# Streaming encoder trunk on one core: the mixer's work dealt out in another order, the per-layer embedding product first, the tail reordered

### What does this kernel compute?

```python
    h = _rmsnorm(x, norm_mix)
    proj = h @ w_in                       # q, fz, inp, g, u_a, u_b, 512 columns each
    f = lb_h + (1.0 - lb_h) * jax.nn.sigmoid(heads(fz))
    o, s_new = _hgrn2_scan(heads(q), jnp.log(f), 1.0 - f, heads(inp), s0, chunk)
    o = _rmsnorm(o, hgrn_norm).astype(x.dtype) * jax.nn.silu(g)
    u = u_a * jax.nn.sigmoid(u_b)
    c = depthwise_causal_conv(u, conv_w, width=31) + conv_b
    c = jax.nn.silu(_layernorm(c, conv_ln_g, conv_ln_b))
    x = x + jnp.concatenate([o, c], axis=-1) @ w_out
    x = x + _moe(_rmsnorm(x, norm_ffn))   # top 4 of 32 experts, 1024 -> 2 x 1024 -> 1024
    x = x + jax.nn.sigmoid(_rmsnorm(x, norm_ple) @ w_ple_gate) * (pe @ w_ple)
    return _rmsnorm(x, norm_final)
```

### What does the change do?

- The convolution's input u is made chunk by chunk, its two projections alternating, so taps are placed among the levels.
- From level 2 on, each level's q and k products cover only the half of the frames that is used, and both are on VectorE (before, q whole on VectorE, k whole on GpSimd).
- The scan takes four chunks at a time: four state updates in one group of matmuls on four row tiles of TensorE, and the outputs likewise; all states are kept.
- The per-layer embedding product and all first halves of the output projection stand ahead of the convolution's normalisation. VectorE's preparations for the router and the experts, with their wait for four output transfers, stand behind it.
- In the tail block 0 is combined and turned first, the gate goes over blocks 0, 2, 1, and block 1 ends in halves.

```diff
-                    ("lev_done", NLEV), ("mixc_ready", H), ("out_mm", 6), ("out_mm", 6), ("pl_mm", 6)]
+                    ("o_mm", NB), ("mixc_ready", H), ("out_mm", 6), ("out_mm", 6), ("pl_mm", 6)]
...
-            for l in range(NLEV):
-                columns(2 + l // 4, [l % 4])
-                level(l)
...
+            columns(2, [0])
+            columns(3, [0])
+            level(0)
+            columns(2, [1])
+            level(1)
+            columns(3, [1])
+            level(2)
+            columns(2, [2])
+            level(3)
+            columns(3, [2])
+            columns(2, [3])
+            level(4)
+            columns(3, [3])
...
+            rows_of(4, 0)
+            level(5)
+            rows_of(4, 1)
+            pe.wait_ge(S["lev_done"], NLEV)
+            turn_keys(0)
+            turn_keys(1)
+            rows_of(4, 2)
+            turn_keys(2)
...
-            def update(i):
-                b, j = divmod(i, 4)
-                if i >= 2:
-                    pe.wait_ge(S["st_ready"], i - 1)
+            chunks_of = (range(0, 4), range(4, 8), range(8, 9))
+
+            def updates(b):
+
                 for h in range(H):
-                    t = mm(ps[:, 1 + i % 2, h * KD:(h + 1) * KD],
-                           KdT[j * CH:(j + 1) * CH, b, h * KD:(h + 1) * KD],
-                           v[j * CH:(j + 1) * CH, b, h * KD:(h + 1) * KD], start=True, stop=True)
+                    for i in chunks_of[b]:
+                        j = i % 4
+                        t = mm(ps[:, UP_BANK[j], h * KD:(h + 1) * KD],
+                               KdT[j * CH:(j + 1) * CH, b, h * KD:(h + 1) * KD],
+                               v[j * CH:(j + 1) * CH, b, h * KD:(h + 1) * KD], start=True, stop=True,
+                               tile_position=(j * CH, 0), skip_group_check=True)
...
+            updates(0)
+            pe.wait_ge(full[5], 16)
+            rows_of(5, 0)
+            pe.wait_ge(S["st_ready"], 4)
+            updates(1)
             outputs(0)
-
-            pe.wait_ge(full[5], 16)
-            wg = slot(5).rearrange("p (c n) -> p c n", c=DC)
-            for i in range(1, NCH):
-                if i in (1, 3, 5):
-                    b = i // 2
-                    bank = free_bank(19 + b)
-                    row_block(hT, wg, b, bank, range(DC), DC - 1).then_inc(S["proj_mm"], 1)
-                if i + 1 < NCH:
-                    update(i + 1)
-                outputs(i)
+            rows_of(5, 1)
+            pe.wait_ge(S["st_ready"], 5)
+            updates(2)
+            pe.wait_ge(S["st_ready"], 7)
+            outputs(1)
+            rows_of(5, 2)
+            pe.wait_ge(S["st_ready"], 8)
+            outputs(2)
...
+            out_first(0)
+            turn_outputs(2)
+            out_first(1)
+            out_first(2)
...
+            for i in range(6):
+                per_layer(i)
...
+            pe.wait_ge(S["pl_ready"], 5)
...
-            for i in PL_ORDER[:4]:
-                per_layer(i)
...
-            per_layer(4)
-            pe.wait_ge(S["pl_ready"][3], 1)
-            per_layer(5)
...
+            last_combine(0)
+            last_combine(2)
+            turn_last(0)
+            last_combine(1)
+            pe.wait_ge(S["h3_ready"], 2)
+            pe.wait_ge(S["gate_in0"], 16)
+            gate_block(0, 0)
+            turn_last(1)
+            turn_last(2)
+            pe.wait_ge(S["gate_in1"], 16)
+            gate_block(0, 1)
+            pe.wait_ge(S["h3_ready"], 6)
+            for b in GATE_ORDER[1:]:
                 for n in range(2):
-                    if b == 0:
-                        pe.wait_ge(S[f"gate_in{n}"], 16)
-                    row_block(h3T, (gate0, gate1)[n], b, PG_BANK[2 * b + n], range(DC), DC - 1
-                              ).then_inc(S["pg_mm"], 1)
+                    gate_block(b, n)
...
+            act.wait_ge(S["gated"], NB)
+            for i in range(6):
+                per_layer(i)
...
-            for i in PL_ORDER[:4]:
-                per_layer(i)
...
+            gate_rows(2, 0)
+            gate_rows(2, 1)
+            square_last(X2[:, 2, :], ss[:, 2:3], 4, 1)
+            root_last(2, 2)
+            gate_rows(1, 0)
+            square_last(X2[:, 1, 0:W], ss[:, 1:2], 5, 2)
+            gate_rows(1, 1)
+
+            fn(lb_m[:, 0:1], lb_m[:, 0:1], ACT.Sqrt)
+            square_last(X2[:, 1, W:D], ss_half, 6, 3)
+            root_last(1, 3)
             act.wait_ge(S["last_rstd"], 1)
-            act.wait_ge(S["y_scaled"], 2)
-            fn(sg[:, 1, :], sg[:, 1, :], ACT.Copy, scale=rstd[:, 1:2]).then_inc(S["y_ready1"], 1)
...
-                nc.gpsimd.tensor_tensor(lk, kf, lev, ALU.mult).then_inc(S["lev_k"], 1)
...
+                if l == 1:
+                    V.tensor_tensor(lq, qf, lev, ALU.mult).then_inc(S["lev_q"], 1)
+                    V.tensor_tensor(lk, kf, lev, ALU.mult).then_inc(S["lev_k"], 1)
+                    return
+
+                m = HALVES[l - 1]
+                q_out, k_out, q_in, k_in, e = (x.rearrange("p (i t) -> p i t", t=2 * m) for x in (lq, lk, qf, kf, lev))
+                V.tensor_tensor(q_out[:, :, m:2 * m], q_in[:, :, m:2 * m], e[:, :, m:2 * m], ALU.mult
+                                ).then_inc(S["lev_q"], 1)
+                V.tensor_tensor(k_out[:, :, 0:m], k_in[:, :, 0:m], e[:, :, 0:m], ALU.mult).then_inc(S["lev_k"], 1)
...
+            level_q(1)
+            exponents(2)
             dve.wait_ge(S["pt_ready"], 1)
-            dve.wait_ge(S["u_ready"], H)
-            taps_done = {}
-
-            def taps(lo, hi):
-                convolve(V, own, range(H), range(lo, hi), U, cacc, par, taps_done, S["conv_ready"])
+            product(0)
+            masked(0)
+            taps(8, 1)
+            level_q(2)
+            exponents(3)
+            masked(1)
+            product(1)
+            taps(2, 2)
+            level_q(3)
+            exponents(4)
+            masked(2)
+            taps(2, 2)
+            level_q(4)
+            exponents(5)
+            masked(3)
+            product(2)
+            taps(9, 3)
+            level_q(5)
+            masked(4)
+            taps(2, 3)
+            product(3)
+            taps(16)
+            masked(5)
...
-            at_tap = 14
-            taps(0, at_tap)
-            for i in range(NCH - 1):
+            taps(22)
+            for i in range(4):
                 state(i)
-                more = (2, 4, 1, 3, 1, 2, 1, 1)[i]
-                taps(at_tap, at_tap + more)
-                at_tap += more
-                if i in (3, 5, 7):
-                    gate(i // 2 - 1)
+                taps(1)
+            taps(3)
+            gate(0)
+            for i in range(4, 8):
+                state(i)
+                taps(2)
             gated(0)
+            taps(2)
+            gate(1)
             state(NCH - 1)
+            over_root(0)
             gated(1)
-            over_root(0)
+            taps(2)
+            gate(2)
+            outputs_gain(0)
             over_root(1)
-            taps(at_tap, CW - 1)
-            outputs_gain(0)
+            taps(2)
+            gated(2)
             outputs_gain(1)
-            gated(2)
-            taps(CW - 1, CW)
+            taps(2)
             over_root(2)
-
-            dve.wait_ge(S["wr_in"], 16)
-            wrc = wr.rearrange("p (c e) -> p c e", c=DC)
-            V.tensor_tensor(wrc, wrc, by_token(R_FFN, DC, E), ALU.mult).then_inc(S["wr_ready"], 1)
-            dve.wait_ge(S["out_done"], 64)
-
-            V.memset(gw[E:2 * E, :], 0.0)
-            V.memset(gw[2 * E:P, :], 0.0).then_inc(S["gw_zero"], 1)
-            V.memset(ybuf[E:2 * E, :], 0.0).then_inc(S["y_ev"], 1)
-            V.memset(ybuf[2 * E:P, :], 0.0).then_inc(S["y_ev"], 1)
+            taps(6)
+            outputs_gain(2)
+            taps(CW * H - sum(taps_made))
 
             cv = cacc[:, :, 0:T]
...
                                 ).then_inc(S["mixc_ready"], 1)
+
+            dve.wait_ge(S["wr_in"], 16)
+            wrc = wr.rearrange("p (c e) -> p c e", c=DC)
+            V.tensor_tensor(wrc, wrc, by_token(R_FFN, DC, E), ALU.mult).then_inc(S["wr_ready"], 1)
+            dve.wait_ge(S["out_done"], 64)
+
+            V.memset(gw[E:2 * E, :], 0.0)
+            V.memset(gw[2 * E:P, :], 0.0).then_inc(S["gw_zero"], 1)
+            V.memset(ybuf[E:2 * E, :], 0.0).then_inc(S["y_ev"], 1)
+            V.memset(ybuf[2 * E:P, :], 0.0).then_inc(S["y_ev"], 1)
 
```

More of the change, by code:

```diff
@@ L98, in link, with convolve @@
         self.engine.wait_ge(self.semaphore, self.inc(ins))
[L101 to L124, removed]
+def convolve(V, own, cc, w, U, out, par, done, ready):
+    tap = par[:, R_END + w * H + cc:R_END + w * H + cc + 1]
+    if w:
+        own.engine.wait_ge(own.semaphore, done[cc])
+    if w == 0:
+        ins = V.tensor_scalar(out[:, cc, :], U[:, cc, 0:CV], tap, par[:, R_CB + cc:R_CB + cc + 1],
+                              ALU.mult, ALU.add)
+    elif w < CW - 1:
```

(287 more changed lines are left out.)

76 lines of the change are left out of this document (27 added, 49 removed).

### What did one profiled run look like?

One profiled execution on the slowest core, in us unless ns is written; L12 is line 12 of the kernel. 1 busy time (PEld: TensorE's weight loads), 2 busy tenths in 40 slices (PEclk: granted clock), 3 DMA queues, 4 the chain that ended last, 5 costly groups with the idle time before them and its releaser, 6 DMA issues.

```text
span 1206.5 us, 14631 instructions
## 1 busy us (share of the span) xinstructions
PE 1121.1 (93%) x5855; PEld 464.2 (38%) x5872; DVE 386.6 (32%) x834; ACT 233.4 (19%) x375; POOL 43.2 (4%) x23
## 2 busy tenths in 40 slices
PE   6999989999999999999989898989899999999976
PEld 5775655433333333333323232323233333333333
DVE  4668985521312212121303030303031212222134
ACT  3531124512021111111120202020211110101024
POOL 1550000100000000000000000000000000000000
PEclk9999979999999999999999999999999999999988
DMA  9913124599999999999999999999999999999921
GB/s 285 372 39 140 70 97 146 202 394 429 427 428 430 429 427 429 429 428 429 429 428 429 430 428 427 430 429 428 429 428 428 429 429 428 429 430 428 416 84 40
DMA packets 44172, 430.78 MB, mean 357 GB/s; under 512 B 4861, under 2 KB 9045, under 8 KB 19471
## 3 DMA queue, kind: packets, MB, share of 16 engines
q1 hardware_dynamic: 40856, 428.83, 85.3%
q10 hardware_dynamic: 3287, 1.54, 0.5%
HBM read 428.53 MB, written 1.83 MB: 357 GB/s over the span
## 4 chain that ended last, share of the span: by engine, by line
PE 58%; DMA 30%; DVE 7%; ACT 2%; issue 1%; ACTq 0%; SPq 0%; DVEq 0%
PE ps L797 28%; DMA ring<-in_w_gate_up 27%; PE ps L816 6%; PE ps L491 5%; PE ps L757 5%; PE ps L501 4%; DVE arena L113 4%; PE ps L721 3%; DMA ring<-in_w_down 3%; PE ps L731 2%; PE ps L525 1%; PE ps L723 1%; PE ps L806 1%; DVE arena L1378 1%; DMA acc<-in_x_prompt 0%
## 5 line engine op out<-in xcount | busy, mean ns | idle before, releaser
L797 PE MATMUL ps<-ring,arena 128*64 128x512 f32 x1536 | 349.8, 598 | 13.4 <-DMA ring<-in_w_gate_up 13.4
L816 PE MATMUL ps<-ring,arena 128*64 128x512 f32 x768 | 173.9, 597 | 20.3 <-ACT arena L1111 10.8
L797 PEld LDWEIGHTS ps<-ring,arena 128*64 128x64 f32 x1536 | 102.5, 136 | 222.9 <-issue 196.2
L797 PE MATMUL ps<-arena 128*64 128x512 f32 x512 | 116.8, 598 | 1.9 <-DMA arena<-in_w_gate_up 1.9
L1695 DVE TENSOR_TENSOR acc<-ps,acc 128x512 f32<-128x512 f32 x64 | 44.2, 691 | 209.4 <-PE ps L757 209.4
L816 PEld LDWEIGHTS ps<-ring,arena 128*64 128x64 f32 x768 | 52.1, 137 | 124.4 <-issue 91.0
L1581 DVE CAST arena<-cst 96x128 bf16 (+1 forms) x17 | 3.8, 223 | 267.8 <-PE ps L797 267.8
L501 PE MATMUL ps<-ring,arena 128*128 128x512 f32 x192 | 85.7, 603 | 0.0
L1111 ACT COPY arena<-ps 128x512 f32<-128x512 f32 x32 | 18.7, 586 | 328.4 <-PE ps L806 328.4
L491 PE MATMUL ps<-arena,ring 128*128 128x288 f32 x256 | 66.1, 417 | 0.4 <-DVE arena L1249 0.4
L816 PE MATMUL ps<-arena 128*64 128x512 f32 x256 | 58.3, 597 | 8.2 <-DMA arena<-in_w_down 5.7
(11 more groups left out here) (269 smaller groups left out, 849.3 us busy)
## 6 DMA issues: line engine op xcount, KB each, us to landing
ring<-in_w_gate_up SPq DMA_DIRECT2D x96, 2048.0 KB, 32.6
ring<-in_w_down SPq DMA_DIRECT2D x48, 2048.0 KB, 33.5
arena<-in_w_gate_up SPq DMA_DIRECT2D x32, 2048.0 KB, 33.0
arena<-in_w_down SPq DMA_DIRECT2D x16, 2048.0 KB, 32.9
ring<-in_w_in SPq DMA_DIRECT2D x5, 2048.0 KB, 22.4
ring<-in_w_out SPq DMA_DIRECT2D x2, 2048.0 KB, 15.9
ring<-in_w_ple_gate SPq DMA_DIRECT2D x2, 2048.0 KB, 33.5
ring<-in_w_in SPq DMA_DIRECT2D x2, 1024.0 KB, 10.3
```

Source lines behind the costliest of these rows:

```text
L797: t = mm(ps[h * 64:h * 64 + 64, G + 2 * e + g, :], xT[:, 2 * kk + c, e * 64:e * 64 + 64], w[:, c, lo:lo + 512], start=False, stop=(kk == 3 ...
L816: t = mm(ps[n * 64:n * 64 + 64, PP + e, :], hidT[:, 4 * e + c, half * 64:half * 64 + 64], w[:, c, n * 512:(n + 1) * 512], start=(half == 0 ...
```

### How fast was the old version?

| what | value |
|---|---|
| median of 3 executions (lowest to highest) | 1208.29 us (1208.0 to 1209.11) |
| the profiled execution's own time | 1208.34 us |
| its span | 1206.5 us |
| busy: TensorE / VectorE / ScalarE / GpSimd | 1121.1 / 386.6 / 233.4 / 43.2 us |
| read from device memory | 428.53 MB |
| moved per second in most slices from 241 us to 1116 us | 427 to 430 GB/s |

### What happened to the run time?

Run time went down by 0.7%.

The changed kernel takes 1198.78 us (median of 4, 1197.96 to 1199.79), the kernel before in the same comparison 1208.14 us: ratio 0.993, 95% interval 0.991 to 0.9949. It is faster by 9.4 us; 1188 us, between 1177 and 1198, were forecast. The profiled execution of after took 1199.4 us, its span is 1197.6 us.

A forecast was written before the change was run, and what follows sets the result against it. The prediction took the expert loop to end on transfers, moving with the mixer, where VectorE bounds the taps. Gains of 7 + 4 + 8 = 19 us gave 1189 us; it predicted 1188 us, between 1177 and 1198.

The forecast's parts named there:

- the mixer: Part ahead of the router: 7 us gained, 5 us from VectorE's shorter way to the normalisation, 2 us from products out of the way.
- the stretch behind the router: The embedding's 6.87 us leave the path, but VectorE's remainder and ScalarE's casts then end the wait: 4 us gained.
- the tail: After the last down weights: gate starts some 4 us earlier, small block's 4 us inside, half a block behind: 8 us gained.
- the mean comes hardly earlier: Convolution's mean on TensorE: about 21 us of products move ahead of it, about 18 us return, so its start hardly changes.
- 18 us returned by the scan: Scan on TensorE: nine chunks estimated at 26 us from 2.07 us per update; four side by side should return about 18.
- this detour: VectorE between mean and normalisation: dropping the output transfer's 2.08 us and its issuing was worth 5 us.
- the 2 us forecast: Between the convolution's mean and the router: 2 us gained from products no longer in the way.
- The taps: Convolution on VectorE: taps placed in its idle time in the levels could end the convolution some 15 us earlier.
- The loop: Expert loop, ending on transfers: it moves earlier as a whole by as much as the mixer is shortened.
- The way to be slower: Four chunks not side by side; TensorE delays the mean by 25 us beyond all gains, to 1214 us; slower 0.03.

### Why was the prediction wrong?

**The main cause.** The change gained 9.4 us. Of the 19 us that were added up, 7 should have come from the mixer, 4 from the stretch behind the router and 8 from the tail; the tail's came, the router's in part, and the mixer lost what the router gained. The kernel before with the new tail alone took 1199.35 us, the whole change 1198.78. The mixer brought nothing, because two things came late, and at nearly the same time, to the convolution's mean, the product on TensorE with which its normalisation begins: VectorE's last tap ended at 171.58 us and TensorE's products that the change had put ahead of the mean at 172.74; before, the mean had started at 168.71. With taps moved ahead of VectorE's longest wait the kernel took 1198.84 us, with the embedding product alone put back behind the router 1203.91, with both 1191.41. Neither alone could help, since the other still held the mean: it started at 171.34 and at 169.78, which is no earlier and 1.1 us earlier once the 1.6 and 2.0 us are taken off by which these traces led at 21 us, ahead of anything that was edited. Together they started it at 162.62 and the expert loop at 223.63, 8.7 and 6.5 us earlier without that lead. That the embedding's return alone cost 5.1 us is more than the hold explains: about 3 us of it were lost in the loop and the tail, in part at a lower clock of TensorE.

**The step that failed** was the mixer's term, 7 us, built on "the mean comes hardly earlier". The prediction's own figures gave less than that: 21 us of products moved ahead of the mean, 18 us returned by the scan, so 3 us later on TensorE, which the sum put at nothing. By the traces the first 128 frames' residual was complete 2.55 us later (the start of its second half's addition went from 194.70 to 197.25). The parts:

- The mean started 4.1 us later (168.71 to 172.84); 0.3 us of this stood already at 21 us, ahead of everything changed. The scan gave back more than the 18 us foreseen: it ended at 135.65 instead of 162, 26.4 us earlier. (The 2.07 us that were taken for one chunk's update belong to the last chunk, at a granted clock of 0.50; others took 1.15 us.) But TensorE then waited 5.21 and 3.10 us for VectorE's scaling of the outputs, and took 25 us of the output projection's first halves and of the embedding from 147.68 on, 21 us more than before. The sum had counted matmuls, not the waits between them.
- Before, VectorE waited for output transfers and cleared buffers between the mean and its use. Getting rid of this detour was priced at 5 us and was worth 2.3: the mean had ended at 170.87 and VectorE had taken it up at 173.28; now it does so 0.1 us after the end.
- From VectorE's first use of the mean to the second halves of the output projection 1.6 us were saved (14.3 to 12.7 us, from start to start), near the 2 us forecast.
- The second halves of the first 128 frames, 16 instructions, took 9.33 us instead of 7.08: TensorE had stood idle for 6.25 us just before, and the granted clock was 0.52 in the stretch from 187.9 to 192.5, where it had been 1.00 for the same products in the kernel before. This 2.25 us was not in the sum.

Together: -4.1 + 2.3 + 1.6 - 2.25, about -2.5 us.

**The taps** should have ended 15 us earlier by use of VectorE's idle time in the levels; they ended 3 us later (168.54 to 171.58). That idle time did go: from 10.55 and 9.48 us to 4.17 and 2.87 us in the two 21 us stretches. It came back later. At 127.8 the next operation in VectorE's program needed the squares of the scan's outputs from ScalarE; ScalarE's program had the third block's gate first, whose projection ended on TensorE at 133.8. That wait was 8.85 us, with 48 taps, 22.7 us of work, standing behind it in the program; with 18 of them put ahead of it, the same wait was 0.57 us. The squares were as late for TensorE: its 5.21 us wait ends on the scaling that VectorE did behind them. Whether ScalarE would have done better to take the squares first was not tried. Another 3.58 us went to the third block's turn, which stood on TensorE behind 7 us of first halves.

**The stretch behind the router** should have become 4 us shorter, since the embedding leaves it. That was right in kind: from the residual's last addition to the first expert product 36.9 us became 34.4, 2.4 us of the 4 forecast. The gather of the first tokens, 4.4 us instead of 3.0, took part of the rest, at a granted clock of 0.68 after a stretch in which TensorE was busy for 1.92 us of 8.6.

**The loop** was to move as a whole, by what the mixer gains, and did: from its first product to the landing of the last weights it took 911.8 us before, 910.9 after, 911.0 with both edits; the longest, 912.5, was with the embedding alone put back. What the mixer gains or loses passes on within about 1.5 us.

**The tail** was right: 63.1 us became 55.0, 8.1 for the 8 forecast. As forecast, the gate's products start 4.1 us sooner behind the last weights and take 3.9 us more, with the small block and a turn among them; behind them 15.3 us became 7.4.

**The way to be slower**, that four chunks would not run side by side, did not come: 32 update instructions for four chunks take 1.17 us, 8 for one chunk had taken 1.15 at full clock (granted clock 1.00 from 119 to 134 us), as in this line of the kernel before:

```profile
122.89 1.15 PE L567 MATMUL ps<-ple,arena 32*128 32x128 f32 x8
```

The Trainium skill, "TensorEngine Tiling (Array Packing)", section "Key Properties", says that different tiles of the array can execute at the same time; this trace agrees, by these two numbers.

The sum as measured: -2.5 + 2.4 + 0.9 + 8.1 = 8.9 us, the difference of the two profiled spans.

### What carries over to other kernels?

When work is moved into an engine's idle time, look for where that engine will wait next: here VectorE stood for 8.85 us at the next wait in its program while 22.7 us of taps stood behind it, and so gave the time back. Ahead of a point that needs two engines, lay both new orders side by side, with waits, not only busy time; where they arrive within a microsecond or two, as here, a single edit can gain no more than that difference, and only the pair of edits tells. And a product is free in an early place only if nothing later on the path waits behind it on the same engine.

### What did the runs show of the hardware?

An idle stretch of TensorE can cost again when it ends. Windows of TensorE (us, busy time, granted clock), of the changed kernel:

```profile
181.70:187.90 6.20, 0.01 (x1) 0.78 0.00 0
187.90:192.50 4.60, 4.60 (x6) 0.52 0.61 192
192.50:197.30 4.80, 4.80 (x12) 1.00 0.65 280
```

and of the kernel before, for the same products:

```profile
176.00:187.60 11.60, 11.51 (x93) 1.00 0.15 31
187.60:194.70 7.10, 7.10 (x18) 1.00 0.64 265
```

The levels behind these means are full speed and half, 2.4 and 1.2 GHz; 0.52 means that nearly the whole stretch ran at the lower. The eight instructions of a mean took 2.21 us directly behind other products and 3.94 us where, with the embedding put back, TensorE had waited 7.56 us. Not every wait did this: the eight instructions of the normalisation's second mean took 3.58 us behind 3.01 us of waiting in the changed kernel (granted clock 0.59), but 2.21 us behind 1.79 us in the kernel before (1.00). The Trainium skill, "TensorE: Matmul & The Clock Gate", section "What's actually happening", says that a gate lets through fewer clock pulses when the engine has been little busy; these rows agree. Here it means that a product taken out of a gap can make what follows the gap slower.
